# First projection before the norm's sum, roots read from PSUM, and accumulators merged by halves

## What was changed

Four parts. The start of the transfers is put in another order, and the first unit of the first projection is issued to TensorE ahead of the norm's sum, which VectorE has reduced to two chunks by running additions. A norm's root is taken by ScalarE straight from PSUM, with the epsilon as its bias, and the reciprocal follows on VectorE. The merge of a tile's two accumulators is two instructions of 512 columns in place of one of 1024, each with its own semaphore. The two sets of transposes go to two PSUM banks (`beside` is `psO`, `psT`), and the second no longer waits until the first has been read.

```diff
@@ sync
-            sp.dma_start(con[:, 0:first], cons[:, 0:first]).then_inc(mean_in, 16)
             sp.dma_start(vec[:], vecs).then_inc(vec_in, 16)
-            sp.dma_start(con[:, first:], cons[:, first:]).then_inc(con_in, 16)
...
-            for j in range(WRING):
-                unit(j, 0)
+            unit(0, 0)
+            sp.dma_start(con[:, 0:first], cons[:, 0:first]).then_inc(mean_in, 16)
+            unit(1, 0)
+            sp.dma_start(con[:, first:], cons[:, first:]).then_inc(con_in, 16)
+            unit(2, 0)
+            unit(3, 0)
@@ tensor
-            pe.wait_ge(mean_in, 16)
-            norm_sum(0)
-            pe.wait_ge(vec_in, 16)
-            pe.wait_ge(con_in, 16)
-            mm(psT[0:12, 0:384], vec[0:32, VEC["rel"]:VEC["rel"] + 12], C("buckets", 384, 32)
-               ).then_inc(relrow_ready, 1)
-
-            project("in", lambda k: chunk(XW, k), chunks=0, ready=xw_ready)
+            def first_sum():
+                pe.wait_ge(mean_in, 16)
+                norm_sum(0, run=1)
+                pe.wait_ge(vec_in, 16)
+                pe.wait_ge(con_in, 16)
+                mm(psT[0:12, 0:384], vec[0:32, VEC["rel"]:VEC["rel"] + 12], C("buckets", 384, 32)
+                   ).then_inc(relrow_ready, 1)
+
+            project("in", lambda k: chunk(XW, k), chunks=0, ready=xw_ready, behind_first=first_sum)
...
-                pe.wait_ge(acc_taken, l * NT + T + 1)
+                pe.wait_ge(turn_taken, turns[0])
                 for q in range(2):
-                    turn([(psT[:, a * P:(a + 1) * P], acc[T][:, (q * 4 + a) * P:(q * 4 + a + 1) * P])
-                          for a in range(4)])
+                    pe.wait_ge(acc_taken if q else acc_half, l * NT + T + 1)
+                    for a in range(4):
+                        m = pe.transpose(beside[1 - q][:, a * P:(a + 1) * P],
+                                         acc[T][:, (q * 4 + a) * P:(q * 4 + a + 1) * P], ident)
+                    m.then_inc(turned, 1)
+                    turns[0] += 1
@@ vector
-                a_ = acc[t % NT].rearrange("p (b n) -> p b n", b=2)
-                tt(a_, pacc, a_, ALU.add).then_inc(acc_taken, 1)
+                for b in range(2):
+                    a_ = acc[t % NT][:, b * 512:(b + 1) * 512]
+                    tt(a_, pacc[:, b, :], a_, ALU.add).then_inc(acc_taken if b else acc_half, 1)
...
-                dve.wait_ge(ss_ready, n + 1)
-                link(ts(var[:, 0:w], psO[:, 0:w] if T is None else psS[:, 0, 0:w], EPS, None, ALU.add))
-                dve.reciprocal(var[:, 0:w], var[:, 0:w]).then_inc(rv_ready, 1)
                 dve.wait_ge(rstd_ready, n + 1)
+                link(dve.reciprocal(rstd[:, 0:w], var[:, 0:w]))
                 scaled(lambda k: part(N, k), lambda k: part(X, k), wcol, rstd[:, 0:w], shift)
...
+            dve.memset(eps_col, EPS)
...
                 ts(chunk(XW, k), chunk(X, k), V("norm1", k), None, ALU.mult).then_inc(xw_ready, 1)
+            for k in range(1, KC - 1):
+                running(k, k + 1, [(chunk(N, 0), chunk(N, k))])
             norm(0, lambda k: V("norm1", k))
...
-                        m = stt(toks(X, k, T), psT[:, a * P:(a + 1) * P], mod[:, gcol + k:gcol + k + 1],
+                        m = stt(toks(X, k, T), beside[1 - q][:, a * P:(a + 1) * P], mod[:, gcol + k:gcol + k + 1],
                                 toks(X, k, T), ALU.mult, ALU.add)
@@ scalar
+            def deviation(n, src, w):
+
+                act.wait_ge(ss_ready, n + 1)
+                f(var[:, 0:w], src[:, 0:w], ACT.Sqrt, bias=eps_col).then_inc(rstd_ready, 1)
...
+                if n == 0:
+                    act.dma_start(crow[:], c_row.partition_broadcast(P)).then_inc(c_in, 16)
                 rows(after)
-                act.wait_ge(rv_ready, n + 1 + (n > 3))
-                f(rstd[:, 0:w], var[:, 0:w], ACT.Sqrt).then_inc(rstd_ready, 1)
+                deviation(n, psO if T is None else psS[:, 0, :], w)
...
             act.dma_start(X[:], x_dram).then_inc(x_in, 16)
-            act.dma_start(crow[:], c_row.partition_broadcast(P)).then_inc(c_in, 16)
             norm(0, [(x_in, 16)] * KC)
```

More of the change, by code:

```diff
@@ L261, in build @@
         first_place = tiny[:, 16:32]
+        eps_col = tiny[:, 62:63]
         XW = Z[:, 37 * S:45 * S]
@@ L295, in build @@
         mean_in, run_ready = sem("mean_in"), sem("run_ready")
+        acc_half = sem("acc_half")
         sig_ready, hsq_ready, pair_ready = sem("sig_ready"), sem("hsq_ready"), sem("pair_ready")
@@ L299, in build @@
         li_ready, li_relu = sem("li_ready"), sem("li_relu")
-        od_sq, od_ss, od_rv, od_rstd, od_ready = (
-            sem(n) for n in ("od_sq", "od_ss", "od_rv", "od_rstd", "od_ready"))
+        od_sq, od_ss, od_rstd, od_ready = (sem(n) for n in ("od_sq", "od_ss", "od_rstd", "od_ready"))
         f_act, f_ready = sem("f_act"), sem("f_ready")
@@ L809, in _ @@
             project("mlp1", lambda k: chunk(AT, k), chunks=n_at(1),
-                    behind_first=lambda: norm_sum(1, sq=Z, run=1))
+                    behind_first=lambda: norm_sum(1, sq=Z, run=2))
             pe.wait_ge(out_taken, OUT0["mlp2"])
@@ L824, in _ @@
             rounds(pe, 32, mlp2_unit)
-            pe.wait_ge(run_ready, 2)
+            pe.wait_ge(run_ready, 3)
             for k in (0, KC - 1):
@@ L855, in ein_unit @@
                 if u == 5:
-                    pe.wait_ge(rv_ready, 5)
+                    pe.wait_ge(ckv_ready, 1)
                 for k in range(KC):
@@ L922, in peer @@
             def peer(l, T, norm):
-                norm_sum(norm, T, run=3 if (l, T) == (0, 0) else None)
+                norm_sum(norm, T, run=4 if (l, T) == (0, 0) else None)
                 rows(1)
@@ L1363, in _ @@
             residual("out", squares=(1, lambda k: chunk(Z, k)))
-            dve.wait_ge(ss_ready, 2)
-            link(ts(var[:, 0:S], psO[:, 0:S], EPS, None, ALU.add))
-            dve.reciprocal(var[:, 0:S], var[:, 0:S]).then_inc(rv_ready, 1)
             dve.wait_ge(rstd_ready, 2)
+            link(dve.reciprocal(rstd[:, 0:S], var[:, 0:S]))
             def hidden_and_ada(j, i):
@@ L1424, in latent @@
                 if part == 0:
-                    dve.wait_ge(ckv_ss, 1)
-                    link(ts(var[:, 0:S], psL[:, 2, 0:S], 4.0, EPS, ALU.mult, ALU.add))
-                    dve.reciprocal(var[:, 0:S], var[:, 0:S]).then_inc(rv_ready, 1)
+                    dve.wait_ge(ckv_ready, 1)
+                    link(dve.reciprocal(rstd[:, 0:S], var[:, 0:S]))
                     return
-                dve.wait_ge(ckv_ready, 1)
                 for k in range(2):
@@ L1448, in subln @@
                 if part == 0:
-                    dve.wait_ge(od_ss, T + 1)
-                    link(ts(var[:, 0:512], psO[:, 0:512], EPS, None, ALU.add))
-                    dve.reciprocal(rstd[:, 0:512], var[:, 0:512]).then_inc(od_rv, 1)
+                    dve.wait_ge(od_rstd, T + 1)
+                    link(dve.reciprocal(rstd[:, 0:512], var[:, 0:512]))
                     return
-                dve.wait_ge(od_rstd, T + 1)
                 o = tile_of(AT, 4, 4, T)
@@ L1815, in attention @@
                             f(AT[:, 0:512], zu(ECKV, 2), ACT.Square).then_inc(ckv_sq, 1)
-                        if a == 2:
-                            act.wait_ge(rv_ready, 5)
-                            f(rstd[:, 0:S], var[:, 0:S], ACT.Sqrt).then_inc(ckv_ready, 1)
+                        if a == 1:
+                            act.wait_ge(ckv_ss, 1)
+                            f(var[:, 0:S], psL[:, 2, 0:S], ACT.Sqrt, scale=4.0, bias=eps_col).then_inc(ckv_ready, 1)
                     if kind == "dsa0":
@@ L1901, in _ @@
                 f(chunk(Z, k), chunk(X, k), ACT.Square).then_inc(sq_ready, 1)
-            act.wait_ge(rv_ready, 2)
-            f(rstd[:, 0:S], var[:, 0:S], ACT.Sqrt).then_inc(rstd_ready, 1)
+            deviation(1, psO, S)
             rounds(act, 32, lambda j, i: (
@@ L1913, in _ @@
             for half in range(2):
-                act.wait_ge(rv_ready, 3 + half)
+                act.wait_ge(rv_ready, 1 + half)
                 f(rstd[:, half * S:(half + 1) * S], var[:, half * S:(half + 1) * S], ACT.Sqrt).then_inc(rstd_ready, 1)
@@ L1934, in _ @@
                 take_ein("ein", u)
-            act.wait_ge(od_rv, 1)
-            f(rstd[:, 0:512], rstd[:, 0:512], ACT.Sqrt).then_inc(od_rstd, 1)
+            act.wait_ge(od_ss, 1)
+            f(var[:, 0:512], psO[:, 0:512], ACT.Sqrt, bias=eps_col).then_inc(od_rstd, 1)
             for o in range(4):
@@ L2007, in even @@
                     f(N[:, 0:512].rearrange("p (c s) -> p c s", c=4), tile_of(AT, 4, 4, T), ACT.Square).then_inc(od_sq, 1)
-                    act.wait_ge(od_rv, 2)
-                    f(rstd[:, 0:512], rstd[:, 0:512], ACT.Sqrt).then_inc(od_rstd, 1)
+                    act.wait_ge(od_ss, 2)
+                    f(var[:, 0:512], psO[:, 0:512], ACT.Sqrt, bias=eps_col).then_inc(od_rstd, 1)
                 peer(0, T, NORM[f"even{T}"], f"eout{T}")
```

## The program it belongs to

```python
def rms_norm(x, w):
    var = jnp.mean(x * x, axis=-1, keepdims=True)
    return x * lax.rsqrt(var + 1e-6) * w

# first block: one layer
z = rms_norm(x, norm1_w) @ w_in            # 5400 columns; then attention, a recurrence, an MLP
x = x + merged @ w_out
x = x + square(relu(rms_norm(x, norm2_w) @ mlp_w1)) @ mlp_w2
x = rms_norm(x, final_norm_w)

# second block: two layers, each a mixer (attention) and a sparse FFN
h = rms_norm(x, norm_mix) * (1 + sc1) + sh1
x = x + g1 * mixer(h)
h = rms_norm(x, norm_ffn) * (1 + sc2) + sh2
x = x + g2 * peer_ffn(h)                   # per token 8 heads x 16 experts out of 16384
...
return rms_norm(x, norm_final)

def peer_ffn(h, ...):                      # e: 128 experts of a token, g: their gates
    act = gelu(einsum('cd,ced->ce', h, u[e]))
    return einsum('ce,ced->cd', g * act, v[e])
```

## The kernel as it stood

| | before |
|---|---|
| median time of 3 runs | 2263.75 us (2262.03 to 2266.02) |
| span of the profiled execution | 2260.2 us |
| busy PE / DVE / ACT / POOL | 74% / 69% / 17% / 49% |
| chain that ended last | PE 34%, DVE 23%, DMA 19%, POOL 14% |
| bytes moved | 760.31 MB, 336 GB/s in the mean |
| GB/s in the first slice (56.5 us), and over most of the second half | 327, and 366 to 410 |

### Its profile

One profiled execution on the slowest core, in us unless ns is written; L12 is line 12 of the kernel. 1 busy time (PEld: TensorE's weight loads), 2 busy tenths in 40 slices (PEclk: granted clock), 3 DMA queues, 4 the chain that ended last, 5 costly groups with the idle time before them and its releaser, 6 DMA issues.

```text
span 2260.2 us, 23292 instructions
## 1 busy us (share of the span) xinstructions
PE 1670.8 (74%) x7212; PEld 1156.3 (51%) x7212; DVE 1557.1 (69%) x3446; ACT 389.1 (17%) x1024; POOL 1113.7 (49%) x1124
## 2 busy tenths in 40 slices
PE   8999999999997356875585668667577876255566
PEld 7887888887877123652273346326344632111112
DVE  4244436545157998779866867987596798977774
ACT  2115211000232022110112211011221201100001
POOL 1000002210002577766755776676477577777774
PEclk9999999999999678987897889799788979588669
DMA  9742349985437999999999999999999999999997
GB/s 327 264 149 84 113 150 386 379 312 204 140 119 257 368 366 391 408 409 401 374 409 401 366 402 409 409 377 408 409 344 408 409 405 368 409 409 410 409 409 284
DMA packets 213804, 760.31 MB, mean 336 GB/s; under 512 B 23096, under 2 KB 30020, under 8 KB 213572
## 3 DMA queue, kind: packets, MB, share of 16 engines
q0 software_dynamic: 161280, 587.27, 66.8%
q1 hardware_dynamic: 47312, 164.97, 20.3%
q10 hardware_dynamic: 5108, 6.77, 0.9%
HBM read 757.86 MB, written 3.43 MB: 337 GB/s over the span
## 4 chain that ended last, share of the span: by engine, by line
PE 34%; DVE 23%; DMA 19%; POOL 14%; issue 8%; ACT 1%; DVEq 0%; SPq 0%; ACTq 0%
PE psL L512 27%; POOL W L503 14%; DMA W<-experts_v,crow 11%; DVE W L1096 8%; DMA W<-experts_u,crow 7%; DVE Z L1008 4%; PE psO L512 3%; PE psT L512 2%; DMA wring<-weights 1%; PE psS L512 1%; DVE Z L1014 1%; DVE mx L1208 1%; DVE Sb L1008 1%; DVE bias L1572 1%; DVE bias L1014 1%
## 5 line engine op out<-in xcount | busy, mean ns | idle before, releaser
L1096 DVE SCALAR_TENSOR_TENSOR W<-W,psL 128x1024 f32<-128x1024 f32 x512 | 610.3, 1217 | 185.9 <-DMA W<-experts_u,crow 180.1
L503 POOL DMA_INDIRECT W<-experts_u,crow x512 | 511.5, 999 | 453.5 <-DVE crow L1011 187.0
L503 POOL DMA_INDIRECT W<-experts_v,crow x512 | 551.1, 1076 | 194.0 <-issue 129.1
L512 PE MATMUL psL<-W,con 128*128 128x512 f32 x604 | 350.3, 717 | 226.9 <-DMA W<-experts_v,crow 160.2
L1008 DVE SCALAR_TENSOR_TENSOR Z<-W,crow,Z 128x1024 f32<-128x1024 f32 x246 | 315.6, 1283 | 59.4 <-DMA W<-experts_v,crow 53.9
L512 PE MATMUL psL<-W,relrow 128*128 128x512 f32 x444 | 259.7, 720 | 111.5 <-DMA W<-experts_v,crow 106.3
L512 PEld LDWEIGHTS psL<-W,con 128*128 128x128 f32 x604 | 123.7, 222 | 418.5 <-issue 322.6
L485 POOL DMA_DIRECT2D W<-ada x96 | 50.9, 531 | 476.3 <-DVE W L1260 466.8
L512 PE MATMUL psL<-N,wring 128*128 128x256 f32 x1024 | 235.1, 389 | 6.1 <-DVE N L1011 4.1
L512 PEld LDWEIGHTS psL<-W,relrow 128*128 128x128 f32 x444 | 91.6, 225 | 258.3 <-issue 226.5
L512 PEld LDWEIGHTS psL<-N,wring 128*128 128x128 f32 x1024 | 196.7, 195 | 38.6 <-issue 9.2
(11 more groups left out here) (237 smaller groups left out, 1603.3 us busy)
## 6 DMA issues: line engine op xcount, KB each, us to landing
wring<-weights SPq DMA_DIRECT2D x311, 512.0 KB, 6.6
W<-ada POOLq DMA_DIRECT2D x96, 512.0 KB, 6.7
W<-experts_u,crow POOLq DMA_INDIRECT x512, 7.9
W<-experts_v,crow POOLq DMA_INDIRECT x512, 7.8
rel_copies<-rel_rows ACTq DMA_DIRECT2D x1, 2304.0 KB
bias<-rel_copies ACTq DMA_DIRECT2D x1, 1536.0 KB, 10.6
X<-x_dram ACTq DMA_DIRECT2D x1, 1024.0 KB, 5.4
bias<-rel_copies ACTq DMA_DIRECT2D x1, 768.0 KB, 6.7
```

What stands on the lines that cost most here:

```text
L503: pool.indirect_dma_start(W[:, slot * D:(slot + 1) * D], None, experts_u if kind == "u" else experts_v, bass.IndirectOffsetOnAxis(ap=idx[: ...
L512: return pe.matmul(o, l, r, start=first, stop=last)
L1096: dve.scalar_tensor_tensor(out=row, in0=row, scalar=1.0, in1=hps, op0=ALU.mult, op1=ALU.mult, accum_out=dots[:, col:col + 1]).then_inc(row ...
```

## Expected

TensorE was taken to bound the first projection, the gathers' transfers most later slices, with a serial end. Savings of 1.8 + 1.9 + 0.4 + 1.5 = 5.6 us gave 2258.2 us, between 2253.5 and 2262.0.

## Timing with the edit

Run time stayed within half a per cent, up by 0.16%.

| | before | after |
|---|---|---|
| median time | 2262.6 us (20 runs) | 2265.82 us (20 runs) |
| ratio to before | | 1.0016, 95% interval 1.0009 to 1.0022 |
| span of the profiled execution | 2260.2 us | 2267.5 us |
| first expert gather issued, in the profile | 714.71 us | 719.75 us |
| start of the last merge to the end of the span | 2260.16 - 2246.05 = 14.11 us | 2267.55 - 2254.60 = 12.95 us |

The change makes the kernel 3.2 us slower. In the two profiles 5.04 us are lost ahead of the first gather and 1.16 us are won behind the last merge. From the first gather to the last merge the kernel before took 1531.3 us and this one 1534.9 us; over the nine profiles of this study this stretch lies between 1531.0 and 1535.2 us in no order that follows the edits, so these 3.5 us are not put down to the change.

What follows compares the result with a forecast made beforehand.

Steps and rivals of the forecast that it cites:

- The norm's saved instruction: Between start and end, before the gathers: one VectorE instruction less, on the path once or twice, 0.4 us won.
- Issuing the projection's first unit ahead of the norm's sum: At the start: first unit takes the sum's place on TensorE, ending at 14.6 us instead of 16.4; 1.8 us, passed on.
- the merge by halves: At the end: first transposes start 0.6 us sooner and VectorE's idle 1.02 us before the second set goes; 1.6 us.
- the shorter last norm: At the end: the added constant, 0.29 us and its hand-over, leaves the norm; 0.3 us won.
- The three inner merges: Between the tiles: each frees VectorE about 1.6 us sooner, 4.8 us in all, a third counted, 1.5 us.
- The strongest way to slower: At the start: constants' tail lands at 19.1 us, second unit starts at 19.9, time 2265 us; slower given 0.06.

## Review

### Why the prediction was wrong

The prediction was 2258.2 us against 2263.75, that is 5.6 us faster; measured were 3.2 us slower. The main cause is the root of the first tile's head norm in the differential attention. In the new order (root on ScalarE first, then the reciprocal) VectorE's reciprocal, 3.35 us for 512 columns, waits for ScalarE's root, and that root stands in ScalarE's program behind two evictions and loads its table (1.28 us) after them. VectorE sat idle for 3.85 us in both profiles of the whole change. TensorE then waited 1.90 us, and its granted clock fell to 1.2 GHz for 3.4 us in one profile and 17.1 us in the other; in the seven profiles of the other kernels it stayed at 2.4 GHz there. With that one norm put back into its old order, in both tiles, the kernel took 0.9983 of the time before (0.9974 to 0.9992), the whole change beside it on the same chip 1.0008 (0.9997 to 1.0019). With the first tile's root merely moved ahead of the two evictions it took 0.9988 (0.9979 to 0.9997). Without that norm's new order the change was thus worth some 0.17%, or 3.8 us, where 5.2 us were forecast for its other parts.

Point by point:

- *The norm's saved instruction, the addition of the constant on VectorE, is worth 0.4 us ahead of the experts' gathers.* This is the step that failed: it took 0.4 us as won where 2.7 and 7.8 us were lost. It counted instructions and took the order for neutral. The addition of the constant does go (0.69 us in the head norm, 0.29 us for 128 columns), but before, the reciprocal needed only the sum and overlapped with whatever ScalarE had to do; now it starts when ScalarE gets to the root. From the latent's first product to the experts' first query product the whole change took 39.4 and 44.6 us, with the head norm put back 36.8, and with all roots put back 36.3. So the head norm cost 2.7 and 7.8 us there, and the experts' own norm 0.46 us, through its exposed table load. Of the head norm's cost some 2.1 us are the later softmax, alike in both profiles of the whole change; the remaining 0.6 and 5.8 us go with the 3.4 and 17.1 us at the lower clock.
- *Issuing the projection's first unit ahead of the norm's sum gives 1.8 us, and all of it is passed on.* Right in its mechanism, too large: the second unit started at 15.2 us instead of the predicted 14.6, and in the six profiles with the new start between 14.6 and 16.2; with the old start the first unit ended at 16.4 to 17.2 us. The first unit waited for its weights until 7.7 to 8.1 us and took 5.2 to 6.5 us. In both profiles of the whole change TensorE then waited for weights near 82 us, 1.23 and 1.54 us, and at 92 us it was level with the kernel before or 0.3 us ahead. With the start alone the kernel took 0.9991 (0.9982 to 1.0000).
- *At the end the merge by halves gives 1.6 us and the shorter last norm 0.3 us.* Of these 1.9 us the profile shows 1.16. The merge by halves gave its 1.6 us, from the merge's start to VectorE's second set. The last norm lost some 0.4 us instead of winning 0.3: where the last sum ran at the full clock (2.19 us), the stretch from the merge to the end was 12.0 us with the old roots and 12.4 with the new, whose table load is exposed. In the first profile of the change that sum ran at a granted clock of 0.56 (3.42 us) and the stretch was 12.95 us.
- *The three inner merges, each 1.6 us sooner, give a third of 4.8 us, taken as 1.5 us.* Not seen. From the first gather to the last merge nine profiles took 1531 to 1535 us, with halves and without. With the merge alone the timed gain, 3.6 us, is more than the 2.1 us of its end, so something may be there; that stays open.
- *The strongest way to slower is the constants' tail, landing at 19.1 us.* It landed at 10.6 us. That the time forecast for this case, 2265 us, is close to the measured one is chance. The danger lay elsewhere, in a stage from which the prediction draws no row on ScalarE's order.

The Trainium skill, in "ScalarE: Activation LUTs", section "What ACT_TABLE_LOAD costs", gives about 1283 ns for the load, and the loads here took 1.28 us; the drain of about 1380 ns that it adds is not seen, as the root began 0.01 us behind its load, and the measurement decides. The Trainium skill, on the same page in "Table sets: the hidden batching unit", asks to batch activations by set; that the latent's earlier root made one more load necessary ahead of the head norm's root is the rule in action: with the latent's root in its old place the load was absent and VectorE's idle time was 2.43 us. The Trainium skill, in "TensorE: Matmul & The Clock Gate", Part 1, "What's actually happening", says that "the default state is throttled, and activity releases the throttle"; the falls behind the wait of 1.90 us agree with that, but not that the clock then stayed down for 17.1 us, in 9.1 of which TensorE was busy for 8.42 us. That the wait brings the fall rests on two profiles with both and seven with neither, where TensorE's longest wait in this attention was 1.02 us, not on an edit that changes the wait alone. Two longer waits that all nine profiles have, of 2.4 us near 126 us and of 2.7 or 3.2 us ahead of the experts' first query product, were each followed by 1.2 GHz.

### What to carry to other kernels

An order of two operations on two engines is not neutral because the work is the same: put the long one where its engine is free, and look at what the other engine has in its program ahead of the short one. Saving an instruction on the engine that waits is worth nothing if the result now passes through the engine that is late; move the short operation forward in that engine's order first. Where a wait is added ahead of TensorE, count the clock that it may lose as well as the wait.

### What the runs showed of the hardware

- An idle time of 1.90 us on TensorE was followed by 1.2 GHz for 3.4 us in one execution of the same program and for 17.1 us in another: the stretch up to the experts took 2.7 and 7.8 us longer than with the old order of that norm, which has no such wait. Idle times of up to 1.02 us in the same attention, in seven profiles, were followed by no fall.
- A table load that stands between two activations costs its 1.28 us and hardly more: in the norm of the attention's heads it began 0.02 us behind the eviction, and the root began 0.01 us behind it.
